# Adding the last two expert pairs' rows into the output with one-hot matrix products instead of through memory

## The chip, the cores and the metric

The kernel runs on one core of a Trainium2 chip. The metric is device time in microseconds of one execution. Five engines work side by side and meet at semaphores: PE (TensorE, matrix products into eight PSUM banks), DVE (VectorE), ACT (ScalarE), POOL (GpSimd) and SP (SyncE, which here only issues DMA transfers). ACT and POOL issue transfers too.

## The reference, cut to what matters

One layer of a streaming encoder: RMSNorm, one projection, two groups of attention heads, an output projection with residual, and then a mixture of experts with residual. The change lies in the last part. There are 640 tokens (512 + 128) of 1024 features and 32 experts of inner width 256; each token goes to two experts.

```python
weights = g_w * jax.nn.softmax(top_v, axis=-1)
expert_id = g_idx * EXPERTS_PER_GROUP + top_i
combine = jnp.sum(jax.nn.one_hot(expert_id, N_EXPERTS) * weights[..., None], axis=1)
y = jnp.zeros_like(hf)
for e in range(N_EXPERTS):
    ye = (jax.nn.silu(hf @ w_gate[e]) * (hf @ w_up[e])) @ w_down[e]
    y = y + combine[:, e:e + 1] * ye
...
y_p = y_p + hier_moe(rms_norm(y_p, norm2_gain[l]), *moe_w)
```

## The kernel before, in words

**Layout.** The tokens are five tiles of 128 (X[:, i, :], i = 0 to 4, one token on each partition). The experts are worked off in 16 pairs, numbered 0 to 15. An expert has 64 slots, so a pair fills the 128 partitions: expert 2p the lower 64, expert 2p+1 the upper 64. If an expert gets more than 64 tokens, a flag (ovf) sends all engines through a slow loop behind the pairs; otherwise they jump over it.

**A pair, step by step.** POOL gathers the pair's token rows from memory (L731, into xs). PE turns them (xs_tr, L2225), DVE copies them out with the norm's gain (xsT, L1669). gate_up (L2236) multiplies with the pair's gate and up weights into bank 2 or 3, ACT applies silu (L1062), DVE multiplies with the up half (hs, L1675), PE turns the result (hidden_tr, L2244), ACT copies it (hTs, L1066). down_proj (L2256) multiplies with the down weights into banks 4 and 5 (even pairs) or 6 and 7 (odd pairs); ACT copies that to ysb (L1077), and POOL scatters the rows of ysb to the places of their tokens in the memory tensor ye_dram (L719), which has two rows a token, one for each of its two experts.

**Order on PE.** In turn p of the loop (L2265 to L2275): gate_up(p), down_proj(p-1), xs_tr(p+1), hidden_tr(p), and for p from 5 to 14 twenty products with the identity whose result nobody reads (warm, L2207). So the down projection of a pair comes after the next pair's gate and up products, which cover its wait for silu, DVE and hTs. The last, down_proj(15), stands alone.

**Weights.** SP issues all weight loads on one queue (L552 to L559): 2 MB of gate and up weights and 1 MB of down weights an expert, into six buffers each. At the end of the queue stand, in this order, gate and up of experts 28 and 29, down of 26 and 27, gate and up of 30 and 31, and down of 28, 29, 30 and 31.

**The end.** When all 16 scatters have landed and all down projections are done, SP loads ye_dram in five transfers of 1 MB, one a token tile (yg, L586). For each tile DVE does X += weight * row twice (L1707, 128 x 1024 elements each), and ACT then issues the store of the tile (y_out, L1103).

## Time and profile before

| what | value |
|---|---|
| time of the runs (three) | median 668.17 us, 668.04 to 670.61 |
| profiled execution, first to last instruction (span) | 668.4 us |
| granted TensorE clock over the span | 0.969 of full |
| PE busy | 601.0 us, 90% |
| DVE busy | 251.0 us, 38% |
| ACT busy | 191.9 us, 29% |
| POOL busy | 88.7 us, 13% |
| transfers | 166.52 MB, mean 249 GB/s |

The share of busy time is a mean over stages with different limits. PE's 90% holds the warm products too, which compute nothing. What the change is worth is read from the last 70 us, where the experts' stage ends and the output is summed and stored.

### The profile page before, as it was taken

To read this page: it belongs to the slowest core of one execution; us is meant where nothing else is said; L and a number is where in the kernel's file an instruction comes from. 1 tells how busy PE (TensorE), PEld (TensorE's weight loads), DVE (VectorE), ACT (ScalarE), POOL (GpSimd) and SP (SyncE) were. 2 spreads that over 40 slices of the span, in tenths; PEclk is the share of its full clock that TensorE was granted. 3 is DMA by queue.
4 is the path that set the end of the run, shared out by engine and by line. 5 is a ranking of instruction groups with operands and counts; after the bars stand their busy time and mean duration, and the time that the engine had idled before them with its cause. 6 is when DMAs were issued, how large, how long until landed. Compare 5 with 4: busy or idle time off the path is not lost.

```text
span 668.4 us, 9410 instructions
## 1 busy us (share of the span) xinstructions
PE 601.0 (90%) x3859; PEld 419.1 (63%) x3859; DVE 251.0 (38%) x536; ACT 191.9 (29%) x439; POOL 88.7 (13%) x125
## 2 busy tenths in 40 slices
PE   4999999999989899978999889999999999999920
PEld 4868787777878676665788773444555555555500
DVE  4733355737548356645334951111111111111106
ACT  4340724322334624547443310111111111111110
POOL 5000000011574200001000120121111111110010
PEclk9999999999999889999899899999999999999975
DMA  8120131111226490038599659999999999999448
GB/s 303 49 94 23 61 141 49 43 64 64 94 91 232 150 425 24 1 137 344 219 414 398 232 172 359 419 424 425 428 422 425 423 427 425 426 423 423 176 159 357
DMA packets 24348, 166.52 MB, mean 249 GB/s; under 512 B 4752, under 2 KB 5328, under 8 KB 11120
## 3 DMA queue, kind: packets, MB, share of 16 engines
q1 hardware_dynamic: 17264, 146.36, 54.4%
q0 software_dynamic: 6320, 16.92, 6.5%
q10 hardware_dynamic: 720, 2.62, 1.0%
q8 instruction: 32, 0.52, 0.3%
q14 instruction: 12, 0.10, 0.1%
HBM read 154.74 MB, written 17.43 MB: 258 GB/s over the span
## 4 chain that ended last, share of the span: by engine, by line
PE 70%; DMA 11%; DVE 7%; ACT 5%; issue 3%; POOL 2%; SPq 2%; POOLq 0%; ACTq 0%; DVEq 0%
PE twin L2236 14%; PE twin L1734 7%; PE twin L1736 7%; PE twin L1735 7%; PE twin L2256 7%; DMA edn<-in_w_dn 6%; PE twin L2207 5%; PE twin L1993 3%; PE twin L1994 3%; PE twin L1995 3%; DMA yg<-ye_dram 2%; PE twin L2225 2%; DMA X<-in_x 1%; PE twin L2074 1%; DVE xsT L1669 1%
## 5 line engine op out<-in xcount | busy, mean ns | idle before, releaser
L2236 PE MATMUL twin<-egu,xsT 128*64 128x512 f32 x512 | 113.4, 595 | 7.1 <-DVE xsT L1669 5.2
L1734 PE MATMUL twin<-wH,hH 128*128 128x512 f32 x240 | 97.4, 406 | 0.0
L1736 PE MATMUL twin<-wH,hL 128*128 128x512 f32 x240 | 94.0, 392 | 0.0
L1735 PE MATMUL twin<-wL,hH 128*128 128x512 f32 x240 | 93.9, 391 | 0.0
L2236 PEld LDWEIGHTS twin<-egu,xsT 128*64 128x64 f32 x512 | 40.6, 137 | 68.8 <-issue 68.2
L1675 DVE TENSOR_TENSOR hs<-sil,twin 128x256 f32<-128x256 f32 x16 | 6.7, 421 | 161.1 <-ACT sil L1062 161.1
L2256 PE MATMUL twin<-edn,hTs 128*64 128x512 f32 x256 | 58.1, 593 | 1.8 <-ACT hTs L1066 1.1
L2207 PE MATMUL twin<-ident 128*128 128x128 f32 x484 | 58.2, 281 | 0.0
L2207 PEld LDWEIGHTS twin<-ident 128*128 128x128 f32 x484 | 56.9, 197 | 0.0
L1062 ACT ACTIVATE sil<-twin 128x256 f32<-128x256 f32 x16 | 6.1, 384 | 163.3 <-PE twin L2236 163.3
L1734 PEld LDWEIGHTS twin<-wH,hH 128*128 128x128 f32 x240 | 45.4, 189 | 10.7 <-issue 1.8
L1736 PEld LDWEIGHTS twin<-wH,hL 128*128 128x128 f32 x240 | 45.2, 188 | 9.8
L1735 PEld LDWEIGHTS twin<-wL,hH 128*128 128x128 f32 x240 | 45.4, 189 | 8.4
L2256 PEld LDWEIGHTS twin<-edn,hTs 128*64 128x64 f32 x256 | 20.4, 137 | 36.5 <-issue 35.2
L1129 DVE SCALAR_TENSOR_TENSOR wL<-win,colt,wH 128x512 fp32r<-128x512 f32 x48 | 40.3, 900 | 5.4 <-ACT wH L761 5.4
L1669 DVE TENSOR_TENSOR xsT<-twin,colt 128x512 f32<-128x512 f32 x32 | 20.6, 686 | 50.1 <-PE twin L2225 50.1
L731 POOL DMA_INDIRECT xs<-hn_dram,idx x16 | 16.1, 1007 | 173.5 <-ACT ysb L1077 152.3
L761 ACT ACTIVATE wH<-win,colt 128x512 fp32r<-128x512 f32 x48 | 30.7, 717 | 8.5 <-DMA win<-in_w_main 8.5
L1077 ACT ACTIVATE ysb<-twin 128x512 f32<-128x512 f32 x32 | 17.4, 595 | 50.8 <-PE twin L2256 50.8
L898 ACT ACTIVATE E<-twin,nm 128x128 f32<-128x128 f32 (+3 forms) x32 | 16.6, 524 | 30.9 <-DVE nm L1354 30.9
L656 POOL TENSOR_TENSOR zV<-zK 128x512 f32<-128x512 f32 x5 | 5.3, 1053 | 145.3 <-ACT zK L785 145.3
L719 POOL DMA_INDIRECT ye_dram<-ysb,dst x16 | 16.1, 1005 | 53.0 <-ACT ysb L1077 49.4
(318 smaller groups left out, 841.4 us busy)
## 6 DMA issues: line engine op xcount, KB each, us to landing
egu<-in_w_gu SPq DMA_DIRECT2D x32, 2048.0 KB, 35.2
edn<-in_w_dn SPq DMA_DIRECT2D x32, 1024.0 KB, 38.7
win<-in_w_main SPq DMA_DIRECT2D x12, 1024.0 KB, 5.1
Kc<-in_cache_kt SPq DMA_DIRECT2D x8, 1024.0 KB, 8.1
Vc<-in_cache_v SPq DMA_DIRECT2D x8, 1024.0 KB, 7.8
X<-in_x SPq DMA_DIRECT2D x10, 512.0 KB, 8.1
yg<-ye_dram SPq DMA_DIRECT2D x5, 1024.0 KB, 8.9
woin<-in_w_out SPq DMA_DIRECT2D x3, 1024.0 KB, 5.1
```

Of the source, the lines that this page charges most:

```text
L761: act.activation(wH[k][:, o], win[k][:, o], ACT.Copy, scale=g1[:, 4 * k + s:4 * k + s + 1]).then_inc(wH_ready, 1)
L1129: dve.scalar_tensor_tensor(out=wL[k][:, o], in0=win[k][:, o], scalar=g1[:, 4 * k + s:4 * k + s + 1], in1=wH[k][:, o].bitcast(F32), op0=ALU ...
L1669: dve.tensor_tensor(xsT[q][:, 4 * hf:4 * hf + 4, :], bank[hf][:, :].rearrange("p (c s) -> p c s", c=4), bc(g2[:, 4 * hf:4 * hf + 4], [P, 4 ...
L1734: pe.matmul(bank[i][:, :], hH[:, d, i, :], wH[k][:, cs], start=(d == 0), stop=False)
L1735: pe.matmul(bank[i][:, :], hH[:, d, i, :], wL[k][:, cs], start=False, stop=False)
L1736: ins = pe.matmul(bank[i][:, :], hL[:, d, i, :], wH[k][:, cs], start=False, stop=(d == DC - 1))
L1993: pe.matmul(out, xH[i % 2][:, c, :], w_high, start=(c == 0), stop=False)
L1994: pe.matmul(out, xH[i % 2][:, c, :], w_low, start=False, stop=False)
L1995: ins = pe.matmul(out, xL[i % 2][:, c, :], w_high, start=False, stop=(c == H - 1))
L2207: pe.matmul(bank[b][:, 0:P], ident[:, :], ident[:, :], start=True, stop=True)
L2236: ins = pe.matmul(bank[2 + q][CAP * j:CAP * j + CAP, :], xsT[q][:, c, j * CAP:(j + 1) * CAP], egu[places[j]][:, c, :], start=(c == 0), sto ...
L2256: ins = pe.matmul(bank[4 + 2 * q + hf][CAP * j:CAP * j + CAP, :], hTs[q][:, f, j * CAP:(j + 1) * CAP], edn[places[j]][:, f, hf * 512:(hf + ...
```

## The change

The rows of pairs 14 and 15 (TURNED) no longer go through memory.

- For each of the two pairs and each token tile a 0/1 matrix OT (slots x tokens) is made during the loop, one of these ten in each of the turns 4 to 13: DVE builds the one-hot rows (L1736 to L1739 of the changed kernel), PE turns them (one_hot_tr), DVE writes OT and sums each slot's weight (wsl).
- Behind the down projection of such a pair ACT writes the weighted rows as yH, in the float32r format (rows_high), DVE the remainder as yL (rows_low), and PE multiplies OT with both (combine: for each tile and each half of 512 features a product with yH and one with yL into the same bank). DVE adds each result to X (y_add).
- On PE down_proj(14) and combine(0), the sums of pair 14, now stand ahead of gate_up(15); the warm products of turn 14 are gone. combine(1) stands at the end. To fit, SP issues the down weights of experts 28 and 29 before gate and up of 30 and 31.
- SP's loads of the rows (yg) wait for the scatters and down projections of pairs 0 to 13 only. Since rows of tokens that belong to pairs 14 and 15 are never written, POOL fills all of ye_dram with zeros early on (one transfer of 5.2 MB), and DVE waits for that before it first writes the tile that served as the zeros.
- The sum of the rows is shared out: for tiles 0 to 3 ACT scales the first row (y0_scaled), POOL adds it to X, DVE adds the second (y_rows); tile 4 is all DVE's.
- Semaphores are merged and some constants share space with OT; that changes no order.

On PE the end of the loop stood so before, from turn 14's gate_up (L2236) on; L2256 is down_proj, L2225 xs_tr, L2244 hidden_tr, L2207 warm:

```order
L2236 MATMUL twin<-egu,xsT 64x512 x16
L2256 MATMUL twin<-edn,hTs 64x512 x8
L2225 MATMUL twin<-ident,xs 128x128 x8
L2244 MATMUL twin<-ident,hs 128x128 x2
L2207 MATMUL twin<-ident 128x128 x20
L2236 MATMUL twin<-egu,xsT 64x512 x16
L2256 MATMUL twin<-edn,hTs 64x512 x8
L2244 MATMUL twin<-ident,hs 128x128 x2
L2256 MATMUL twin<-edn,hTs 64x512 x8
```

and in the changed kernel, from the same gate_up (now L2339; L2359 is down_proj, L2328 xs_tr, L2347 hidden_tr, L2387 and L2388 combine, nine more pairs of which follow the first at the "..."):

```order
L2339 MATMUL twin<-egu,xsT 64x512 x16
L2359 MATMUL twin<-edn,hTs 64x512 x8
L2328 MATMUL twin<-ident,xs 128x128 x8
L2347 MATMUL twin<-ident,hs 128x128 x2
L2359 MATMUL twin<-edn,hTs 64x512 x8
L2387 MATMUL twin<-yH,OT 128x512
L2388 MATMUL twin<-yL,OT 128x512
...
L2339 MATMUL twin<-egu,xsT 64x512 x16
L2347 MATMUL twin<-ident,hs 128x128 x2
L2359 MATMUL twin<-edn,hTs 64x512 x8
```

The second down projection moved ahead of the last gate_up, with the twenty products of combine(0) between them, and nothing stands any more between the last gate_up and the last hidden_tr.

On DVE the changed kernel ends so, from the last pair's gating (hs, L1721) on; L1753 is rows_low, L1761 y_add, L1800 y_rows (the skipped slow loop is at the "..."). Before, ten of the row sums (L1707) stood there alone:

```order
L1721 TENSOR_TENSOR hs<-sil,twin 128x256
L1753 SCALAR_TENSOR_TENSOR yL<-twin,sskq,yH 128x512 x2
L1779 TENSOR_LOAD ovf
...
L1800 SCALAR_TENSOR_TENSOR X<-yg,wk,X 128x1024 x3
L1761 TENSOR_TENSOR X<-X,twin 128x512 x2
L1800 SCALAR_TENSOR_TENSOR X<-yg,wk,X 128x1024
L1761 TENSOR_TENSOR X<-X,twin 128x512 x2
L1800 SCALAR_TENSOR_TENSOR X<-yg,wk,X 128x1024 x2
L1761 TENSOR_TENSOR X<-X,twin 128x512 x6
```

All row sums and all adds of combine(1) stand behind the last rows_low on DVE, in one line.

The diff, cut to what the prediction speaks of (wk holds the two weights of a token, Mp and rn its pairs and rounds, qk its slots):

```diff
+TURNED = (PAIRS - 2, PAIRS - 1)
+SCAT = PAIRS - len(TURNED)
+P_OH = 4
...
+        yH, yL = at("yH", 11 * KW, D, F32R), at("yL", 12 * KW, D, F32R)
+        ohA, ohB = at("ohA", 27 * KW + 768, P), at("ohB", 27 * KW + 768 + P, P)
...
+        OT = [at(f"OT{j}", ARENA + 5 * P * j, 5 * P, F32R) for j in range(2)]
...
+        def comb_bank(j, m):
+            return bank[m % 8 if j else (0, 1, 2, 4, 5)[m % 5]]
...
             for e in range(NBUF, NE + 2, 2):
+                if e == NE - 2:
+                    sp.wait_ge(dn_done, e // 2 - 3)
+                    down_of(e - 2)
+                    down_of(e - 1)
                 if e < NE:
                     sp.wait_ge(gu_done, e // 2 - 2)
                     gate_up_of(e)
                     gate_up_of(e + 1)
+                if e == NE - 2:
+                    continue
                 if e > NBUF:
                     sp.wait_ge(dn_done, e // 2 - 3)
                     down_of(e - 2)
...
-                sp.wait_ge(st_y[k], PAIRS // 2 * 16)
-            sp.wait_ge(dn_done, PAIRS)
+                sp.wait_ge(st_y[k], SCAT // 2 * 16)
+            sp.wait_ge(dn_done, SCAT)
             for i in range(NT):
...
+            pool.wait_ge(zeroed, 2)
+            pool.wait_ge(z_free, 1)
+            pool.dma_start(ye_dram.rearrange("(j p) d -> p j d", p=P),
+                           ATt[:, 0:D].unsqueeze(1).broadcast_to([P, 2 * NT, D])).then_inc(st_states, 16)
...
-                for p in range(PAIRS + (not first) - late, PAIRS):
+                for p in range(PAIRS + (not first) - late, SCAT if first else PAIRS):
                     scatter(p)
...
+            pool.wait_ge(ysum, 2 * NT)
+            for i in range(NP):
+                pool.wait_ge(y0_scaled, i + 1)
+                pool.tensor_tensor(X[:, i, :], X[:, i, :], yg[i][:, 0:D], ALU.add).then_inc(y0_ready, 1)
...
+            def rows_high(j):
+                p = TURNED[j]
+                act.wait_ge(dn_done, p + 1)
+                act.wait_ge(oh_ready, NT * (j + 1))
+                if j:
+                    act.wait_ge(comb_done, 2 * NT * j)
+                for hf in range(2):
+                    act.activation(yH[:, hf * 512:(hf + 1) * 512], bank[4 + 2 * (p % 2) + hf][:, :], ACT.Copy,
+                                   scale=wsl[:, j:j + 1]).then_inc(ysb_ready, 1)
             for p in range(PAIRS):
+                if p - 1 in TURNED:
+                    rows_high(0)
                 silu(0, p, p % 2)
-                if p:
+                if p and p - 1 not in TURNED:
                     rows(0, p - 1, (p - 1) % 2, p < 3)
                 hidden(0, p, p % 2)
-            rows(0, PAIRS - 1, 1, False)
+            rows_high(1)
...
+            for i in range(NP):
+                act.wait_ge(ld_x[i], 3 * 16)
+                act.activation(yg[i][:, 0:D], yg[i][:, 0:D], ACT.Copy, scale=wk[:, 0, i:i + 1]).then_inc(y0_scaled, 1)
             for i in range(NT):
-                act.wait_ge(ysum, 2 * (i + 1))
+                act.wait_ge(ysum, 2 * NT + 2 * (i + 1))
                 act.dma_start(y_out[i], X[:, i, :]).then_inc(st_out, 16)
...
+                if i == 0:
+                    dve.wait_ge(st_states, 16)
...
+            def row_weights():
+                for j, p in enumerate(TURNED):
+                    step(dve.tensor_scalar(wd[:, j], Mp[:, 0, :, :, p], 0.0, None, ALU.is_gt))
+                    step(dve.scalar_tensor_tensor(out=wd[:, j], in0=rn[:, :, :], scalar=0.0, in1=wd[:, j],
+                                                  op0=ALU.is_equal, op1=ALU.mult))
+                    step(dve.tensor_tensor(wd[:, j], wd[:, j], wk[:, :, :], ALU.mult))
+            def one_hot(m):
+                j, i = divmod(m, NT)
+                for k, t in enumerate((ohA, ohB)):
+                    ins = dve.tensor_scalar(t[:, :], iota128[:, :], qk[:, k, i:i + 1], wd[:, j, k, i:i + 1],
+                                            ALU.is_equal, ALU.mult)
+                step(ins)
+                dve.tensor_tensor(ohA[:, :], ohA[:, :], ohB[:, :], ALU.add).then_inc(oh_in, 1)
+                dve.wait_ge(oh_turned, m + 1)
+                dve.tensor_scalar(OT[j][:, i * P:(i + 1) * P], bank[0][:, 0:P], 0.0, None, ALU.not_equal)
+                ins = dve.tensor_reduce(wslp[:, j, i:i + 1], bank[0][:, 0:P], AX.X, ALU.add)
+                if i == NT - 1:
+                    step(ins)
+                    ins = dve.tensor_reduce(wsl[:, j:j + 1], wslp[:, j, :], AX.X, ALU.add)
+                ins.then_inc(oh_ready, 1)
+            def rows_low(j):
+                p = TURNED[j]
+                for hf in range(2):
+                    dve.wait_ge(ysb_ready, 2 * p + hf + 1)
+                    o = slice(hf * 512, (hf + 1) * 512)
+                    dve.scalar_tensor_tensor(out=yL[:, o], in0=bank[4 + 2 * (p % 2) + hf][:, :], scalar=wsl[:, j:j + 1],
+                                             in1=yH[:, o].bitcast(F32), op0=ALU.mult, op1=ALU.subtract
+                                             ).then_inc(yL_ready, 1)
+            def y_add(j, i, hf):
+                m = 2 * NT * j + 2 * i + hf
+                dve.wait_ge(comb_done, m + 1)
+                o = slice(hf * 512, (hf + 1) * 512)
+                dve.tensor_tensor(X[:, i, o], X[:, i, o], comb_bank(j, 2 * i + hf)[:, :], ALU.add).then_inc(ysum, 1)
             for p in range(PAIRS):
+                if p - 1 in TURNED:
+                    rows_low(0)
+                    for i in range(NT):
+                        for hf in range(2):
+                            y_add(0, i, hf)
                 gated(0, p, p % 2)
                 if p + 1 < PAIRS:
                     xsT_out(0, p + 1, (p + 1) % 2)
+                if p == P_OH:
+                    row_weights()
+                if 0 <= p - P_OH < 2 * NT:
+                    one_hot(p - P_OH)
+            rows_low(1)
...
+            def y_rows(i):
+                dve.wait_ge(ld_x[i], 3 * 16)
+                if i < NP:
+                    dve.wait_ge(y0_ready, i + 1)
+                for k in range(0 if i == NP else 1, 2):
+                    step(dve.scalar_tensor_tensor(out=X[:, i, :], in0=yg[i][:, k * D:(k + 1) * D],
+                                                  scalar=wk[:, k, i:i + 1], in1=X[:, i, :], op0=ALU.mult, op1=ALU.add))
+            y_rows(0)
+            y_rows(1)
+            y_rows(2)
             for i in range(NT):
-                dve.wait_ge(ld_x[i], 3 * 16)
-                for k in range(2):
-                    if 2 * i + k:
-                        dve.wait_ge(ysum, 2 * i + k)
-                    dve.scalar_tensor_tensor(out=X[:, i, :], in0=yg[i][:, k * D:(k + 1) * D],
-                                             scalar=wk[:, k, i:i + 1], in1=X[:, i, :], op0=ALU.mult,
-                                             op1=ALU.add).then_inc(ysum, 1)
+                if i in (1, 2):
+                    y_rows(i + 2)
+                for hf in range(2):
+                    y_add(1, i, hf)
...
+                    if isinstance(r, int) and hf == 0 and 0 <= p - 2 - P_OH < 2 * NT:
+                        pe.wait_ge(oh_ready, p - 2 - P_OH + 1)
...
+            def one_hot_tr(m):
+                pe.wait_ge(oh_in, m + 1)
+                pe.transpose(bank[0][:, 0:P], ohA[:, :], ident[:, :]).then_inc(oh_turned, 1)
+            def combine(j):
+                p = TURNED[j]
+                free = 8 if j else 5
+                pe.wait_ge(oh_ready, NT * (j + 1))
+                pe.wait_ge(ysb_ready, 2 * p + 2)
+                pe.wait_ge(yL_ready, 2 * j + 2)
+                if j:
+                    pe.wait_ge(ysum, 2 * NT)
+                else:
+                    pe.wait_ge(xsT_ready, 2 * PAIRS)
+                for m in range(2 * NT):
+                    i, hf = divmod(m, 2)
+                    if m >= free:
+                        pe.wait_ge(ysum, 2 * NT * j + m - free + 1)
+                    o = slice(hf * 512, (hf + 1) * 512)
+                    pe.matmul(comb_bank(j, m)[:, :], OT[j][:, i * P:(i + 1) * P], yH[:, o], start=True, stop=False)
+                    pe.matmul(comb_bank(j, m)[:, :], OT[j][:, i * P:(i + 1) * P], yL[:, o], start=False, stop=True
+                              ).then_inc(comb_done, 1)
             xs_tr(0, 0, 0, 0)
             for p in range(PAIRS):
+                if p - 1 in TURNED:
+                    down_proj(0, p - 1, (p - 1) % 2, *first_places(p - 1))
+                    combine(0)
                 gate_up(0, p, p % 2, *first_places(p))
-                if p:
+                if p and p - 1 not in TURNED:
                     down_proj(0, p - 1, (p - 1) % 2, *first_places(p - 1), first=p < 3)
                 if p + 1 < PAIRS:
                     xs_tr(0, p + 1, (p + 1) % 2, (p + 1) // 2)
                 hidden_tr(0, p, p % 2)
-                if 5 <= p < PAIRS - 1:
+                if 5 <= p < PAIRS - 2:
                     warm(20, 2 + (p + 1) % 2)
+                if 0 <= p - P_OH < 2 * NT:
+                    one_hot_tr(p - P_OH)
             down_proj(0, PAIRS - 1, 1, *first_places(PAIRS - 1))
...
+            combine(1)
```

## Rows read from the trace of the kernel before

**Rows 1.** Busy time by stage: stretch, its length, engines, PEclk, DMA share, GB/s

```profile
400.00:620.00 220.00, 213.25 (x1212) 113.08 (x1213) 24.45 (x44) 26.03 (x57) 26.86 (x27) 1.00 1.00 418
620.00:640.50 20.50, 19.38 (x110) 9.33 (x108) 1.53 (x3) 2.45 (x6) 1.96 (x2) 1.00 0.32 133
650.40:665.40 15.00, 0.00 (x0) 0.00 (x0) 12.85 (x10) 0.00 (x0) 0.00 (x0) 0.50 1.00 399
665.40:668.40 3.00, 0.00 (x0) 0.00 (x0) 0.00 (x0) 0.00 (x0) 0.00 (x0) 0.50 0.44 178
```

**Rows 2.** Chain that ended last: start, length in us, engine and line

```profile
475.90 7.02 PE twin L2236 x32
...
524.38 7.08 PE twin L2236 x32
...
608.67 7.09 PE twin L2236 x32
...
624.90 7.02 PE twin L2236 x32
...
636.82 3.68 PE twin L2256 x16
```

**Rows 3.** Timeline of the last two pairs: start, us, engine, line, idle before

```profile
620.47 0.38 ACT L1066 ACTIVATE hTs<-twin 128x256 f32<-128x256 f32 x1 [0.16 <-PE twin L2244]
...
631.97 0.39 ACT L1062 ACTIVATE sil<-twin 128x256 f32<-128x256 f32 x1 [11.11 <-PE twin L2236]
...
632.38 0.42 DVE L1675 TENSOR_TENSOR hs<-sil,twin 128x256 f32<-128x256 f32 x1 [11.28 <-ACT sil L1062]
...
635.28 0.44 PE L2244 MATMUL twin<-ident,hs 128*128 128x128 f32 x2
...
640.52 1.08 ACT L1077 ACTIVATE ysb<-twin 128x512 f32<-128x512 f32 x2 [3.75 <-PE twin L2256]
```

**Rows 4.** DMA to landing, down weights issued at 585.96, then scatter of 621.09

```profile
DMA to landing us min/median/max: 41.6/41.6/41.6
...
DMA to landing us min/median/max: 7.6/7.6/7.6
```

**Rows 5.** Timeline of PE in the projection: float32r products

```profile
20.00 0.39 PE L1735 MATMUL twin<-wL,hH 128*128 128x512 f32 x1
20.23 0.39 PE L1736 MATMUL twin<-wH,hL 128*128 128x512 f32 x1
```

**Rows 6.** Groups of DVE and ACT by form: count, busy us, mean ns

```profile
L1379 DVE SCALAR_TENSOR_TENSOR mixL<-twin,colt,mixH 128x512 fp32r<-128x512 f32 x5 | 3.7, 747 | 1.9 <-ACT mixH L923 1.9
...
L1707 DVE SCALAR_TENSOR_TENSOR X<-yg,wk,X 128x1024 f32<-128x1024 f32 x10 | 12.8, 1285 | 19.7 <-DMA yg<-ye_dram 19.3
...
L923 ACT ACTIVATE mixH<-twin,colt 128x512 fp32r<-128x512 f32 x5 | 3.4, 686 | 0.0
...
L1023 ACT ACTIVATE hn<-X,r 128x1024 f32<-128x1024 f32 x5 | 5.7, 1147 | 3.3 <-DVE r L1482 3.3
```

**Rows 7.** Timeline of DVE in the output projection and the router

```profile
376.21 1.28 DVE L1463 TENSOR_TENSOR X<-X,twin 128x512 f32<-128x512 f32 x2
...
379.89 0.21 DVE L1582 TENSOR_TENSOR cmpr<-rk,thr 128x54 f32<-128x54 f32 x1
```

**Rows 8.** Timeline of POOL and DVE, 191 to 210 us

```profile
191.25 4.02 POOL L656 TENSOR_TENSOR zV<-zQ 128x512 f32<-128x512 f32 x4
...
202.42 6.41 DVE L1337 TENSOR_TENSOR zQ<-zQ,rkq 128x512 f32<-128x512 f32 x5
...
202.59 7.14 POOL L675 TENSOR_TENSOR zGR<-zGR,ro 128x512 f32<-128x512 f32 x5 [2.53 <-DVE ro L1334]
```

**Rows 9.** Line L1208, first writes of AT: ns min/median/max, first to last start

```profile
L1208 DVE COPY_PREDICATED AT<-tri,twin x20: 289/296/306, 112.3 to 149.1; 128x128 f32<-128x128 uint32 x20
```

**Rows 10.** Busy time by stretch around a pause of PE

```profile
228.00:230.00 2.00, 0.65 (x9) 0.51 (x8) 2.00 (x3) 1.98 (x3) 1.37 (x2) 1.00 0.60 215
...
232.00:234.00 2.00, 2.00 (x7) 1.52 (x7) 1.22 (x5) 0.67 (x4) 0.00 (x0) 0.50 0.94 330
```

132 lines of the change are left out of this document (70 added, 62 removed).

## The prediction

> **What bounds the kernel now.** I read the stages first. From 400 to 620 us the transfers run without a gap (DMA share 1.00, 418 GB/s) and PE is busy 213 of 220 us: the weights set the pace and PE keeps up. From 620 to 640.5 the transfers fall to 0.32 while PE works on; from 650.4 to 665.4 they are full again with PE idle and DVE adding; the last 3.0 us are the last store [rows 1]. The chain of waits then shows PE going from product to product through the last pairs: gate_up(14) starts at 608.67, gate_up(15) at 624.90, down_proj(15) at 636.82 and ends at 640.50 [rows 2]. I call that end D. Behind it come ACT's copy [rows 3], the last scatter, the loads of ye_dram and the sums: 668.4 - 640.5 = 27.9 us in which PE does nothing. So the time is D plus a tail, and the change alters both.
>
> **Earlier stages.** The zeros for ye_dram are 5.24 MB, which no row before shows being stored; at the 418 GB/s of rows 1 they take 12.5 us. POOL issues them after the first projection tile is copied out. DVE waits for them before its first write of AT, at 112.3 us [rows 9]; the weight loads they run beside are each 1 MB. Bounds: nothing, or 4 us, a third of the 12.5, if a weight load came late by that much. I take 0: that first tile is one of thirty, and AT is written after half of them.
>
> **Making OT, turns 4 to 13.** PE gains one 128 x 128 transposition a turn: hidden_tr's two take 0.44 us [rows 3], so one 0.22, and 0.25 with the hand-over. In turn 4, which has no warm products, PE must also wait until DVE has made the weights and the first one-hot tile: six tiny operations of 0.21 us and three larger of about 0.3, each with a wait, some 2.3 us (the tiny ones [rows 7]). Is that covered? Where PE is alone in setting the pace a turn takes (524.38 - 475.90)/3 = 16.16 us. From gate_up(6) at 475.90 eight such turns would reach 605.2, but gate_up(14) started at 608.67 [rows 2], so PE lost 3.5 us waiting for weights. The addition is 2.3 + 10 x 0.25 = 4.8 us. It uses up the 3.5 and leaves PE 1.3 us late. Bounds: 0, if turn 4's wait is taken up as the weights were, and 2.5, if the 3.5 us were not slack of the last turns.
>
> **The order on PE in the last turn.** Before, the warm products covered the time from 620.4 to 624.9. Now down_proj(14) starts when hTs(14) is there, 620.47 + 0.38 = 620.9 [rows 3]. Its weights: down of 28 was issued at 585.96 and landed 41.6 us later, at 627.6 [rows 4], and that of 29 follows by 2.5 us (1 MB at 418 GB/s); both stand now ahead of two loads of 2.1 MB, 10.0 us, so they land by 617.6 and 620.1, in time. It ends at 620.9 + 3.65 = 624.55, by the 3.68 of rows 2.
> Then a pause. ACT's two halves of yH: 0.69 us, the second 0.6 later [rows 3, 6], done at 625.9. DVE's yL: 0.75 each [rows 6], the second after ACT's second, done at 626.65. PE idles 2.1 us.
> combine(0): twenty products. Two of the same size and format follow each other by 0.23 us [rows 5], so 4.6 us for twenty. DVE's ten adds follow each other by 0.6 (1.28 for two [rows 7]); with five banks the tenth pair of products waits for the fifth add, which ends at 627.5 + 4 x 0.6 + 0.7 = 630.6; so combine(0) ends at 631.1. The weights of gate_up(15) now stand behind two more loads of 1 MB and come 5.0 us later; before they were there by 624.90, so now by 629.9, 1.2 us ahead of need. It ends at 631.1 + 7.1 = 638.2 [rows 2].
> Now nothing covers pair 15's wait for silu 0.39, gating 0.42, turning 0.44 and hTs 0.38 [rows 3], with four hand-overs of 0.06: 1.9 us. down_proj(15) runs from 640.1 to 643.75. D is 3.25 us later by order alone, and with the 1.3 from above 4.55: D = 645.05.
>
> **The tail.** What goes: the last scatter, the wait for it and the loads behind it. The loads are issued when the scatter of pair 13 has landed, 621.09 + 7.6 = 628.7 [rows 4], plus 1.3; they take 12.5 us and two thirds of the bandwidth between 620 and 640.5 is free [rows 1], so all five are there by about 645 to 648 and the first, which is wanted first, by 638. Hidden. What comes, in us after D:
> - ACT writes yH until 1.3. Only then, in its order, does it scale tile 0's first row: 128 x 1024 from SBUF, 1.15 [rows 6], done at 2.5, the others 1.1 apart.
> - POOL adds it to X. Four products of 128 x 512 took it 4.02 us [rows 8], so an add of 1024 takes 2.0: tile 0 at 4.55.
> - DVE's y_rows, 1.29 each [rows 6], wait for POOL tile by tile, and both read X and the loaded rows from SBUF. Where they did this before, they held each other up: DVE's five operations of 512 with two SBUF inputs took 6.41 us beside POOL's five in 7.14 [rows 8], 1.43 a pair instead of 1.0 and 0.6 side by side. So 2.9 us for a pair of 1024, and three pairs follow tile 0: 4.55 + 8.7 = 13.3, and y_rows(2) is done 0.3 later at 13.6.
> - Then DVE alone: y_add of tile 0 1.3, y_rows(3) 1.3, tile 1 1.3, y_rows(4) twice 1.3, and the six adds of tiles 2 to 4 at 0.6: 10.2. That is 23.8. combine(1)'s products need 4.6 us from 2.2 on and the last two banks free after tile 0's adds; they lie beside this.
> - The last store 3.0 [rows 1].
> Sum 26.8, against 27.9 before: 1.1 us gained, since a chain through three engines takes the place of the loads.
> The Trainium skill, page "SBUF — State Buffer", section "Who interferes with whom", says that a VectorE instruction with two SBUF inputs and a GpSimd instruction that reads SBUF exclude each other, the second waiting until the first is through. The trace agrees in part, with 1.43 us a pair: less than the 1.65 of strict turns, more than the 1.0 of free running. By strict turns the three pairs take 3 x 3.3 = 9.9 us, and the sum would be 1.2 longer; that lies at the upper end of the forecast's own range.
>
> **Sum.** 668.4 + 1.3 (pace) + 3.25 (order) - 1.1 (tail) = 671.85 for an execution like the profiled one. Its span is 0.2 above the median of the runs, so I predict 671.6, 3.4 us or half a per cent over the median. About 0.5% is what a measurement of this kernel can tell from no change, so this case lies on the line to slower.
>
> **Rivals.**
> (a) POOL and DVE don't hold each other up. Then y_rows(2) needs only POOL's third add at 8.6 and ends at 9.9 instead of 13.6: 3.7 less, 667.9. For it: y_rows needs only every other 2 us of DVE, so it could fall between POOL's reads; against: DVE's five in 6.41 [rows 8]. This is the side of not slower; with PE on time as well (c) it would be 666.6. It decides if y_rows(0) ends within 2 us of its start.
> (b) PE's clock falls in the pause. The rows show a pause of PE inside 228 to 230 (busy 0.65 of 2.00 us), and from 232 on the granted clock at 0.50, the lower of its two levels, 1.2 GHz [rows 10]. The new pause of 2.1 us before combine(0) is about as long. Products then follow each other by 0.46 instead of 0.23, combine(0) becomes PE's instead of DVE's and takes 9.2 if all of it is slow; with gate_up(15) partly slow as well I take 2.5 us: 674.1. It decides if the new pause lowers the clock as that one did; the warm products that kept PE busy here are gone. Against: between 400 and 620 PE is idle 6.75 us in all, in short pieces, and the clock stays at 1.00 [rows 1].
> (c) The pace is no loss: the transposition is short and PE waits for the weights as before. 671.6 - 1.3 = 670.3.
> (d) The change doesn't do what it says: the loads of rows don't run ahead, because they stand behind the weights on the same queue or because the scatter of 13 lands late. The first is wanted at D + 1.3; they would have to be 8 us late to matter, then the tail is the old one and the time 668.2 + 4.55 = 672.7.
>
> **Chances.** Forecast 0.37 (its own range 670.5 to 672.8), (a) 0.23, (b) 0.18, (c) 0.12, (d) 0.05, and 0.05 for a tail shorter than I can price. Slower by over 0.5% means above 671.5: half of the forecast, (b), (d) and a little of (a): 0.43. Within 0.5%: the other half, (c) and most of (a): 0.43. Faster, below 664.8: what is left, 0.14, from (a) with a pace on time and shorter operations than the nearest rows. The range reaches from 665.0, 2.9 below (a), to 675.5, 1.4 above (b), which leaves 2 in 10 outside.
>
> **What will show it.** The start of gate_up(15): 632.4 (624.9 before). D: 645.05. DVE's three first y_rows longer than 1.29 each, or with gaps for POOL, and ended 13.6 after D. The granted clock after down_proj(14): 1.00, or 0.50 by (b). gate_up(5) about 2.5 us later against gate_up(4) than before, and gate_up(14) at 610.0. The store of the last tile 23.8 after D. I am wrong if the tail behind D is under 23 us, if D is under 643, or if the projections before 112 us wait for weights.

## The result, and the profile after

| | before | changed |
|---|---|---|
| median of four runs each, side by side | 669.39 us (668.04 to 671.31) | 677.25 us (674.47 to 678.78) |
| profiled execution: device time, span | about 670.4 (worked out), 668.4 us | 675.92, 674.1 us |

The time of the profiled execution before was not noted with its span. In every execution of that kernel that has both, the time is 1.9 to 2.1 us above the span, so it was about 670.4.

The ratio is 1.0101, with a 95% interval from 1.0068 to 1.0135: the change makes the kernel 1% slower. (The ratio is estimated from all the runs; the two medians alone give 1.0117.) The forecast was 671.6 us, with a range up to 675.5; the median lies above that range, and 5.65 us above the forecast. Six more runs of the same kernel, shown below, gave 1.0108 (1.0074 to 1.0141).

First the stages of the changed kernel, to be held against [rows 1] (stretch, its length, PE, PEld, DVE, ACT and POOL busy, PEclk, DMA share, GB/s):

```profile
400.00:620.00 220.00, 213.60 (x1212) 109.13 (x1214) 38.73 (x101) 25.23 (x55) 27.02 (x27) 0.99 1.00 418
620.00:645.94 25.94, 21.62 (x100) 9.28 (x96) 9.18 (x15) 3.50 (x7) 0.98 (x1) 1.00 0.71 290
645.94:661.00 15.06, 3.87 (x16) 2.93 (x16) 11.36 (x6) 5.42 (x6) 11.29 (x4) 0.77 0.01 4
661.00:670.90 9.90, 2.07 (x4) 1.16 (x4) 9.78 (x13) 0.00 (x0) 0.00 (x0) 0.50 0.42 170
670.90:674.10 3.20, 0.00 (x0) 0.00 (x0) 0.00 (x0) 0.00 (x0) 0.00 (x0) 0.50 0.73 294
```

The loads of the rows have left the tail: DMA share 0.01 from 646 to 661, where [rows 1] had 1.00, and 0.71 in place of 0.32 beside the last pairs. But DVE, with POOL in the first half, works until 24.9 us behind D, so the tail is as long as it was: 28.1 us in place of 27.9.

The chain of waits (start, length, engine and line) answers to [rows 2]:

```profile
496.47 7.02 PE twin L2339 x32
...
610.35 7.02 PE twin L2339 x32
617.37 3.43 PE twin L2359 x16
620.80 1.02 PE twin L2328 x8
622.52 3.68 PE twin L2359 x16
626.22 0.70 ACT yH L1116
626.94 1.42 DVE yL L1753 x2
633.42 7.04 PE twin L2339 x32
642.28 3.68 PE twin L2359 x16
```

The reader finds the three terms here. Gate_up(14) starts at 610.35 (608.67 before). Down_proj(14) now stands ahead of gate_up(15), then PE waits for ACT and DVE, then come the twenty products, and gate_up(15) starts at 633.42 (624.90 before). D, the end of down_proj(15), is 642.28 + 3.68 = 645.96 (640.50 before): 5.5 us later.

The tail in the timeline of ACT, DVE and POOL, to be held against [rows 6, 8]:

```profile
645.99 1.26 ACT L1116 ACTIVATE yH<-twin,sskq 128x512 fp32r<-128x512 f32 x2 [3.75 <-PE twin L2359]
647.14 4.26 ACT L1144 ACTIVATE yg<-yg,wk 128x1024 f32<-128x1024 f32 x4
...
650.94 9.88 DVE L1800 SCALAR_TENSOR_TENSOR X<-yg,wk,X 128x1024 f32<-128x1024 f32 x3 [2.83 <-POOL X L775]
660.85 1.28 DVE L1761 TENSOR_TENSOR X<-X,twin 128x512 f32<-128x512 f32 x2
662.06 1.28 DVE L1800 SCALAR_TENSOR_TENSOR X<-yg,wk,X 128x1024 f32<-128x1024 f32 x1
...
667.21 3.68 DVE L1761 TENSOR_TENSOR X<-X,twin 128x512 f32<-128x512 f32 x6
...
648.44 11.29 POOL L775 TENSOR_TENSOR X<-X,yg 128x1024 f32<-128x1024 f32 x4 [24.75 <-ACT yg L1144]
```

Three y_rows beside POOL take 9.88 us, 3.29 each; the same operation alone, from 662.06, takes 1.28. The single instructions show how the two share the time:

```profile
653.14 3.31 POOL L775 TENSOR_TENSOR X<-X,yg 128x1024 f32<-128x1024 f32 x1
654.30 3.24 DVE L1800 SCALAR_TENSOR_TENSOR X<-yg,wk,X 128x1024 f32<-128x1024 f32 x1
656.42 3.32 POOL L775 TENSOR_TENSOR X<-X,yg 128x1024 f32<-128x1024 f32 x1
657.58 3.24 DVE L1800 SCALAR_TENSOR_TENSOR X<-yg,wk,X 128x1024 f32<-128x1024 f32 x1
```

They end at 656.45, 657.54, 659.74 and 660.82: each y_rows 1.08 or 1.09 us after POOL's add, and the next add 2.20 us after that. They take turns, 3.28 us a pair.

The same look at the kernel before, inside the stretch of [rows 8]:

```profile
204.42 1.52 DVE L1337 TENSOR_TENSOR zQ<-zQ,rkq 128x512 f32<-128x512 f32 x1
205.35 1.49 POOL L675 TENSOR_TENSOR zGR<-zGR,ro 128x512 f32<-128x512 f32 x1
205.86 1.52 DVE L1337 TENSOR_TENSOR zQ<-zQ,rkq 128x512 f32<-128x512 f32 x1
206.80 1.49 POOL L675 TENSOR_TENSOR zGR<-zGR,ro 128x512 f32<-128x512 f32 x1
```

These end at 205.94, 206.84, 207.38 and 208.29: DVE about 0.55 us after POOL, POOL 0.90 after DVE. That is also turn by turn, 1.45 us a pair.

In this profile the part before 400 us has nothing of the loss: the store of zeros took 19.9 us to land, the first write of AT is at 112.5 us (112.3 in [rows 9]), and gate_up(0) starts at 400.13, where it was 400.04.

### The profile page after: what moved, and what is told of

Read it like the earlier page. It is cut to its first block, busy times and chain, and to the rows that moved or that the text cites. A ratio compares the mean times of both kernels' runs of the same rounds, so it can differ in the third digit from the quotient of the medians.

```text
span 674.1 us, 9523 instructions
## 1 busy us (share of the span) xinstructions
PE 608.5 (90%) x3869; PEld 418.6 (62%) x3869; DVE 280.9 (42%) x614; ACT 196.4 (29%) x443; POOL 99.2 (15%) x128
## 4 chain that ended last, share of the span: by engine, by line
PE 76%; DVE 10%; ACT 5%; issue 3%; POOL 3%; DMA 2%; SPq 0%; DVEq 0%; ACTq 0%; POOLq 0%
PE twin L2339 17%; PE twin L2359 8%; PE twin L1835 7%; PE twin L1836 7%; PE twin L1837 7%; PE twin L2308 7%; PE twin L2094 3%; PE twin L2095 3%; PE twin L2096 3%; DVE X L1800 2%; PE twin L2328 2%; DMA X<-in_x 1%; DVE xsT L1715 1%; PE twin L2030 1%; POOL zK L687 1%
## 5 line engine op out<-in xcount | busy, mean ns | idle before, releaser
L2339 PE MATMUL twin<-egu,xsT 128*64 128x512 f32 x512 | 115.1, 602 | 4.4 <-DVE xsT L1715 4.4
L2339 PEld LDWEIGHTS twin<-egu,xsT 128*64 128x64 f32 x512 | 38.0, 138 | 70.6 <-issue 70.5
L2359 PE MATMUL twin<-edn,hTs 128*64 128x512 f32 x256 | 57.9, 593 | 0.9 <-ACT hTs L1095 0.9
L1721 DVE TENSOR_TENSOR hs<-sil,twin 128x256 f32<-128x256 f32 x16 | 6.7, 422 | 114.8 <-ACT sil L1091 114.8
L2308 PE MATMUL twin<-ident 128*128 128x128 f32 x444 | 53.9, 282 | 0.0
L2308 PEld LDWEIGHTS twin<-ident 128*128 128x128 f32 x444 | 52.6, 198 | 0.0
L2359 PEld LDWEIGHTS twin<-edn,hTs 128*64 128x64 f32 x256 | 19.2, 137 | 35.9 <-issue 34.4
L1106 ACT ACTIVATE ysb<-twin 128x512 f32<-128x512 f32 x28 | 15.2, 596 | 42.7 <-PE twin L2359 42.7
L2328 PEld LDWEIGHTS twin<-ident,xs 128*128 128x128 f32 x128 | 13.7, 140 | 13.4 <-issue 12.2
## 6 DMA issues: line engine op xcount, KB each, us to landing
ye_dram<-AT POOLq DMA_DIRECT2D x1, 5120.0 KB, 19.9
```

Of the source, the lines that this page charges most:

```text
L2308: pe.matmul(bank[b][:, 0:P], ident[:, :], ident[:, :], start=True, stop=True)
L2328: ins = pe.transpose(bank[hf][:, c * P:(c + 1) * P], xs[q][:, (4 * hf + c) * P:(4 * hf + c + 1) * P], ident[:, :])
L2339: ins = pe.matmul(bank[2 + q][CAP * j:CAP * j + CAP, :], xsT[q][:, c, j * CAP:(j + 1) * CAP], egu[places[j]][:, c, :], start=(c == 0), sto ...
L2359: ins = pe.matmul(bank[4 + 2 * q + hf][CAP * j:CAP * j + CAP, :], hTs[q][:, f, j * CAP:(j + 1) * CAP], edn[places[j]][:, f, hf * 512:(hf + ...
```

## The experiments

In the profiles of these kernels gate_up(0) starts anywhere from 396 to 401 us (at 400.15 and 396.22 in two profiles of one kernel, the one with the zeros alone), so the table counts from there. It is worked out, to about 0.1 us, from the profiled execution of each kernel: starts of gate_up(0) and gate_up(14), end of down_proj(15) (D), span. Medians and ratios are over all runs.

| kernel | gate_up(0) to gate_up(14) | gate_up(14) to D | D to end | median | ratio to before |
|---|---|---|---|---|---|
| before | 208.6 | 31.8 | 27.9 | 668.4 to 669.4 | 1 |
| changed | 210.2 | 35.6 | 28.1 | 677.25 | 1.0101 |
| changed, again | 209.5 | 37.1 | 28.2 | 677.30 | 1.0108 |
| all sums on DVE | 211.3 | 35.6 | 25.0 | 671.07 | 1.0043 |
| shorter turns | 209.4 | 37.3 | 28.1 | 676.64 | 1.0119 |
| old order | 208.5 | 31.1 | 33.9 | 674.63 | 1.0088 |
| early sums | 211.4 | 35.6 | 20.4 | 668.69 | 0.9997 |
| filled pause | 209.0 | 35.7 | 28.2 | 674.32 | 1.0071 |
| both pauses filled | 208.8 | 35.7 | 28.1 | 674.60 | 1.0079 |
| late loads | 208.5 | 37.2 | 32.8 | 680.60 | 1.0170 |
| old order, merged | 210.0 | 31.2 | 23.8 | 665.76 | 0.9919 |
| the same, diagonal tiles | 210.2 | 31.1 | 22.7 | 662.76 | 0.9899 |

**All sums on DVE.** The theory was: D is later by order, and the tail gains nothing because its sums go through three engines that hold each other up. The rival: DVE's own length is what counts, and ACT and POOL do relieve it.

```diff
-            for i in range(NP):
-                act.wait_ge(ld_x[i], 3 * 16)
-                act.activation(yg[i][:, 0:D], ...).then_inc(y0_scaled, 1)
...
-                pool.tensor_tensor(X[:, i, :], X[:, i, :], yg[i][:, 0:D], ALU.add).then_inc(y0_ready, 1)
...
-                for k in range(0 if i == NP else 1, 2):
+                for k in range(2):
```

> All ten row sums are DVE's again (128 x 1024, 1.29 us each); ACT scales nothing and POOL adds nothing in the tail; the order on PE, the loads and the one-hot products stay. Theory (the tail is long because the sums go through ACT, POOL and DVE in turn, and POOL and DVE hold each other up): behind rows_low, at D + 2.5, DVE has 10 x 1.29 + 10 x 0.61 = 19.0 us of work without a wait, then the store of 2.9: the tail falls from 28.15 to about 24.5, the span from 674.1 to about 670.5, and the time lies within 0.5% of the kernel before. D stays at 646. Rival (hold-up does not matter, DVE's own length does): ACT and POOL had taken four of the ten sums, 4 x 1.29 = 5.2 us, off DVE, so taking them back makes it up to 5 us longer: span 676 to 679.

DVE's timeline in this kernel:

```profile
644.90 1.41 DVE L1746 SCALAR_TENSOR_TENSOR yL<-twin,sskq,yH 128x512 fp32r<-128x512 f32 x2 [5.39 <-ACT yH L1112]
646.63 7.89 DVE L1791 SCALAR_TENSOR_TENSOR X<-yg,wk,X 128x1024 f32<-128x1024 f32 x6 [0.33 <-issue]
```

Six sums in 7.89 us, 1.31 each: DVE does both rows of three tiles in less than it took for one row of each beside POOL. The tail is 25.0 us, 3.1 shorter, and the ratio falls to 1.0043 (1.0018 to 1.0068). The rival falls: four operations fewer on DVE cost more than they saved. Part of the gain is the 2.83 us that DVE no longer waits for POOL's first add. But the kernel stays above the one before, so the tail is not the whole loss.

**Shorter turns.** The weights of the slots are made in turn 2, and each turn has one warm product less.

```diff
-                if p == P_OH:
+                if p == P_OH - 2:
                     row_weights()
...
-                    warm(20, 2 + (p + 1) % 2)
+                    warm(19, 2 + (p + 1) % 2)
```

> The six tiny operations on the weights of the slots are made in turn 2 in place of turn 4, and each turn has 19 warm products in place of 20. Theory (the pace is a small part, 1.6 us at gate_up(14)): gate_up(14) starts at about 608.7 in place of 610.3, held there by the weights as in the kernel before, and the time falls by 1.5 to 2 us. Rival (pace with the clock it costs is most of the loss): without the wait of PE in turn 4 the granted clock does not fall at 463 us either, nor later, and the time falls by 4 us or more, to that of the kernel before plus 2.

Not a microsecond was won (1.0119, from 1.0092 to 1.0145), so neither the theory's gain nor the rival's came. Its chain of waits leaves PE in the middle of the turns:

```profile
532.85 4.74 SPq L537
537.64 3.30 SPq L540
540.98 42.11 DMA edn<-in_w_dn
...
609.73 7.09 PE twin L2339 x32
```

PE is early now and waits for a down load of 42.11 us; gate_up(14) comes 209.4 us after gate_up(0), where it was 208.6 before the change. So the weights set the floor. Where the clock did not fall and no weight came late (old order, late loads), PE reached gate_up(14) at 208.5 without any shortening of the turns, and the pace of PE is worth nothing. That the clock did not fall at 463 us was as the rival said, but it fell later, as the table shows between gate_up(14) and D: that is taken up under the clock, below.

**Old order.** PE's and the loads' order of before, combine(0) behind down_proj(15), yH and yL twice.

```diff
-                if p - 1 in TURNED:
-                    down_proj(0, p - 1, (p - 1) % 2, *first_places(p - 1))
-                    combine(0)
...
             down_proj(0, PAIRS - 1, 1, *first_places(PAIRS - 1))
+            combine(0)
```

> The order on PE of the kernel before (gate_up(15), down_proj(14), hidden_tr(15), down_proj(15), with the warm products of turn 14) and its order of loads; combine(0) stands behind down_proj(15), each of the two pairs has its own yH and yL, and DVE's adds of combine(0) stand behind both rows_low; ACT's scaling, POOL's adds and the early loads of rows stay. Rival (the order on PE is the loss): D returns to about 642 and the time falls by 4 us. Theory (the order only moves work: ten adds of DVE, 6.1 us, lay ahead of gate_up(15) and come back behind D): D 642, the first POOL add at about 648.5 as it was, and the time stays within 1.5 us of the changed kernel's.

D comes back by 4.5 us against gate_up(14) (31.1 for 35.6), and the tail grows by 5.8. Two lines of DVE and POOL show where it went:

```profile
642.28 6.06 DVE L1752 TENSOR_TENSOR X<-X,twin 128x512 f32<-128x512 f32 x10
...
648.43 11.28 POOL L769 TENSOR_TENSOR X<-X,yg 128x1024 f32<-128x1024 f32 x4 [26.00 <-DVE X L1752]
```

POOL's first add starts at 648.43; in the changed kernel it was 648.44. The ten adds of pair 14, which the new order hides beside gate_up(15), take 6.06 us behind D here. The time is 1.0088 (1.0055 to 1.0121), within the interval of the changed kernel. So the order is no loss by itself that these runs can tell: it buys 6 us of DVE for 4 us of PE, and the tail spends both.

**Early sums.** As all sums on DVE, and the first six stand ahead of rows_low(1).

```diff
+            for i in range(3):
+                y_rows(i)
+            with dve.If(dve.value_load(ovf[0:1, 0:1]) < 1):
+                rows_low(1)
```

> As the run with all row sums on DVE, and the sums of tiles 0 to 2 stand ahead of rows_low(1) on DVE, so that they start when the rows land and not behind D. Theory (the rows lie in SBUF from 637 to 648 us and nobody sums them, because every sum stands behind D in DVE's order; what ends the kernel is DVE's queue): D stays at 646, rows_low(1) ends at 648, behind it stand 4 sums of 1.29 and ten adds of 0.61, 11.3 us, and the store 2.9: span about 662, that is 12 us below the changed kernel and 6 below the kernel before. Rival (the end is set by D and what PE still has to do, or by the loads of rows landing late): span not under 668.

Half a miss. The time falls to that of the kernel before (0.9997), but not by the 12 us that I had written:

```profile
643.03 0.42 DVE L1714 TENSOR_TENSOR hs<-sil,twin 128x256 f32<-128x256 f32 x1 [5.49 <-ACT sil L1087]
644.19 7.89 DVE L1789 SCALAR_TENSOR_TENSOR X<-yg,wk,X 128x1024 f32<-128x1024 f32 x6 [0.73 <-issue]
```

The sums start at 644.19 and not at 637, since in DVE's order the gating of pair 15 (hs) stands ahead of them, and that waits for gate_up(15): 5.49 us of idle DVE that the new order on PE causes. The expectation had overlooked this wait.

**The changed kernel again, and the clock.** Rival (b) of the prediction was a fall of the clock in the pause before combine(0).

> The changed kernel once more, word for word, as the measure for the others of this row of runs. Its four runs so far lay between 674.5 and 678.8 us, with granted clocks of 0.963 to 0.973, so about 676.5 with both kinds among them.

In the first profile there was no such fall, but another, that the prediction had not named, behind the stall of turn 4 (2.96 us in which PE waits for DVE to make the first one-hot tile). Busy time by stretch, the changed kernel first:

```profile
459.00:462.00 3.00, 0.09 (x1) 0.10 (x1) 2.61 (x11) 0.36 (x1) 2.01 (x2) 1.00 1.03 440
463.00:466.40 3.40, 3.40 (x10) 0.98 (x8) 0.00 (x0) 0.00 (x0) 0.00 (x0) 0.51 1.01 422
...
628.60:632.00 3.40, 3.40 (x15) 2.81 (x16) 2.65 (x5) 0.00 (x0) 0.00 (x0) 1.00 0.21 88
```

and the same kernel in the second profile:

```profile
463.00:466.40 3.40, 3.40 (x18) 1.15 (x16) 0.00 (x0) 0.00 (x0) 0.00 (x0) 1.00 0.98 407
...
625.80:627.70 1.90, 0.00 (x0) 0.00 (x0) 1.24 (x2) 1.20 (x2) 0.00 (x0) 1.00 0.30 125
627.80:631.10 3.30, 2.98 (x7) 2.43 (x8) 1.48 (x4) 0.00 (x0) 0.00 (x0) 0.50 0.23 94
```

PE does next to nothing from 459 to 462 in the first, and behind it ten products pass in 3.4 us in place of 18, at the lower level. In the second the same stall of 2.96 us is followed by 1.00, and the fall comes behind the pause of combine(0). The table shows the price: where the clock fell behind turn 4 (changed, all sums on DVE, early sums), gate_up(14) is 1.6 to 2.8 us late; where it fell in the pause (changed again, shorter turns, late loads), gate_up(14) to D is 37.1 to 37.3 in place of 35.6. Each of these six profiles has one of the two, and none has both. Not all of the lateness of gate_up(14) is the clock's: weights that came late make it differ without any fall, from 208.5 to 210.0 in the changed versions (merged has 210.0), and in the kernel before from 208.6 to 209.7 (a profile with the zeros). The fall itself is seen nearer by: gate_up(6) starts 80.0 us after gate_up(0) in the first profile and 78.3 in the second, 1.7 us later.

A pause does not always lower the clock. The stall of 2.96 us was followed by the lower level in four of nine profiles (the three named and the diagonal tiles), the pause of 2.43 us in three of six. What decides it is not shown.

**Filled pause, and both pauses filled.** Warm products stand in the pause, then in the stall too.

```diff
                 pe.wait_ge(oh_ready, NT * (j + 1))
+                if j == 0:
+                    warm(11, 3)
...
+                if p == P_OH:
+                    warm(10, 2 + (p + 1) % 2)
```

> Eleven pairs of products with the identity whose result nobody reads, 2.5 us at 0.11 a product, fill PE's pause of 2.43 us between down_proj(14) and combine(0). Theory (the order and the tail make the loss; in the profiled execution the granted clock stayed at 1.00 through this pause): the time stays within 0.3% of the changed kernel's, 0.1 us later if anything. Rival (in other executions the clock falls in this pause and combine(0) and gate_up(15) run at half of it; the runs of clock 0.963, 2.7 us longer, are those): these runs go, the spread shrinks and the median falls by 1 to 2.6 us.

> As the run with eleven pairs of unread products in the pause before combine(0), and ten more pairs, 2.2 us, in the stall of turn 4 (2.96 us), so that neither of the two new pauses of PE is left. Theory (the two pauses cost the clock some of the executions: a fall behind turn 4, 3.4 to 6.8 us at the lower level, and a fall behind down_proj(14), 3.4 us, 1.4 us of time): gate_up(5) at the full clock in the profile, gate_up(14) at 208.6 after gate_up(0), where the weights hold it, D 244.3 after it, and a median of 0.5 to 1.5 us below that of the run with the first filling alone, at a ratio of about 1.005. Rival (the falls are of the executions, not of the pauses): the same spread and median as the changed kernel.

The pause in the profile of the first:

```profile
622.40:624.80 2.40, 2.40 (x23) 2.40 (x23) 1.41 (x2) 1.27 (x2) 0.00 (x0) 1.00 0.32 135
624.80:628.00 3.20, 3.20 (x17) 2.66 (x16) 2.47 (x5) 0.00 (x0) 0.00 (x0) 1.00 0.24 100
```

PE is busy throughout, the clock stays up, and gate_up(14) to D is 35.7 in both; in the profiles whose pause passed without a fall it was 35.6. With both filled no fall is left between 400 and 640 us in the profile: gate_up(14) at 208.8 and D 244.5 us behind gate_up(0), 0.2 from what was written beforehand, against 245.8 and 246.6 in the two profiles of the changed kernel. The ratios fall to 1.0071 (1.0044 to 1.0099) and 1.0079 (1.0051 to 1.0107). So in the profiles the falls cost 1.3 to 2.1 us at D. But the rest of the rivals' signs did not come. The spread did not shrink: the nine runs with the pause filled lie between 671.6 and 678.4 us, the longest of them at a mean clock of 0.963, and the ten with both filled between 669.7 and 677.4, against 674.0 to 678.6 for the six of the changed kernel. The second filling did not save more. And the intervals of these ratios overlap with the changed kernel's. That the fillings keep the clock up is seen in one profile each and fits; with falls behind only some of the unfilled pauses it is not proved, and what makes the longest executions is not shown.

**Late loads.** The loads of the rows wait for all down projections.

```diff
-            sp.wait_ge(dn_done, SCAT)
+            sp.wait_ge(dn_done, PAIRS)
```

> The only edit: the loads of the rows wait for all sixteen down projections, as they did before, in place of fourteen. Theory (the early loads are hidden and are what the tail of the changed kernel lives on): they are issued at D + 0.2, the first lands some 6 us later at about 652.5, ACT, POOL and DVE start 4 to 5 us later, the others land 2.5 apart, faster than the 3.3 of a pair: the time rises by 4 to 5 us, to 681. Rival (the rows of tile 0 are wanted no sooner, since ACT, POOL and DVE wait for others behind D): no more than 1 us later.

```profile
649.72 1.15 ACT L1144 ACTIVATE yg<-yg,wk 128x1024 f32<-128x1024 f32 x1 [4.53 <-DMA yg<-ye_dram]
...
651.02 11.31 POOL L775 TENSOR_TENSOR X<-X,yg 128x1024 f32<-128x1024 f32 x4 [30.99 <-ACT yg L1144]
```

ACT waits 4.53 us for the first rows, and the tail is 4.7 us longer, as expected. So rival (d) does not hold: the loads do run ahead, and that part of the change is worth 4.7 us.

**The kernel before with the zeros alone**, run in two rows of twelve:

```diff
+            pool.wait_ge(at_zero, 2)
+            pool.wait_ge(z_free, 1)
+            pool.dma_start(ye_dram..., ATt[:, 0:D]...).then_inc(st_zero, 16)
...
+                if i == 0:
+                    dve.wait_ge(st_zero, 16)
```

> The kernel before with one part of the change alone: POOL's early store of 5.2 MB of zeros into ye_dram, and DVE's wait for it ahead of its first write of AT. Every row of ye_dram is written over later, so the output is the reference's. Theory (the zeros cost nothing; in the profiled executions gate_up(0) starts at 400.13 with them and at 400.04 without): the same time as before, ratio 1.000 within 0.003. Rival (the zeros hold up weight loads or the gating of the clock in the first 100 us, and part of the loss in the medians, which is 1.5 to 2 us larger than that of the profiled executions, comes from there): slower by 1.5 us or more.

> The kernel before with the store of zeros once more, since its first twelve runs left it open: ratio 1.0019, from 0.9995 to 1.0042. Theory (the zeros cost nothing): over both rows of runs the interval holds 1.000 and the estimate falls towards it. Rival (the zeros shift the odds of the slower kind of early stage and cost about 1.3 us): again 1.002 or more.

The ratios are 1.0019 (0.9995 to 1.0042) and 0.9999 (0.9974 to 1.0025). The first left the rival open, the second does not bear it out. The mean of all 24 runs with the zeros is 669.6 us and that of the 80 runs of the kernel before 669.1, so a cost of the zeros is not shown, and one of about 1 us is not excluded.

**Old order, merged.** If DVE's queue sets the end, DVE must have less to do and start sooner. The old order lets pair 15's gating be done early; one bank takes the products of both pairs, so ten adds go.

```diff
+                    for w, t in enumerate((yH, yL)):
+                        ins = pe.matmul(bank[m % 8][:, :], OT[j][:, i * P:(i + 1) * P],
+                                        t[j][:, hf * 512:(hf + 1) * 512], start=(j + w == 0), stop=(j + w == 2))
...
+            for j in range(2):
+                y_rows(j)
+                with dve.If(dve.value_load(ovf[0:1, 0:1]) < 1):
+                    rows_low(j)
```

> The old order on PE and of the loads; yH and yL apart for each pair; for each tile and half one bank takes four products (two of pair 14, two of pair 15), so DVE adds ten times in place of twenty; all row sums are DVE's, those of tiles 0 and 1 ahead of rows_low(1), and since the gating of pair 15 is done at 633 in this order, they can start when the rows land, at about 637. Theory (DVE's queue behind the landing rows sets the end): D 642; from 637.4 DVE has 10 x 1.29 + 2 x 1.41 + 10 x 0.61 = 21.8 us and two jumps of 0.5, so it ends at 660, span about 663, some 5 us below the kernel before for executions with like early stages, a ratio of about 0.992. Rival (the rows land too late to be summed before D, so the sums start at D + 4 as before the change): D + 4 + 19 + 3 = 668, no gain.

```profile
633.95 0.42 DVE L1705 TENSOR_TENSOR hs<-sil,twin 128x256 f32<-128x256 f32 x1 [11.28 <-ACT sil L1081]
639.08 2.60 DVE L1776 SCALAR_TENSOR_TENSOR X<-yg,wk,X 128x1024 f32<-128x1024 f32 x2 [4.70 <-DMA yg<-ye_dram]
...
647.88 5.24 DVE L1776 SCALAR_TENSOR_TENSOR X<-yg,wk,X 128x1024 f32<-128x1024 f32 x4
...
656.99 4.87 DVE L1745 TENSOR_TENSOR X<-X,twin 128x512 f32<-128x512 f32 x8
```

Now DVE waits for the rows themselves (4.70 us, until 639.08, which is 1.7 later than written) and then works almost without a gap until 661.9. The ratio is 0.9919 (0.9887 to 0.9951), the 0.992 that was written: faster than both kernels. Several things changed at once here (the order, the merged products, all sums on DVE and earlier), and no run tells how the gain divides among them.

**The same with diagonal tiles.** Three of the ten row sums become float32 products of PE.

```diff
+ONPE = ((0, 3), (0, 4), (1, 4))
...
+                                pe.matmul(bank[m % 8][:, :], dg[n][:, :],
+                                          yg[i][:, k * D + hf * 512:k * D + (hf + 1) * 512],
+                                          start=(n < 2), stop=False)
```

> The version with the old order and merged products, with three of the ten row sums (the first row of tile 3, both rows of tile 4) taken from DVE: PE multiplies a 128 x 128 diagonal tile of the weights with the loaded rows, in float32, into the same bank as the one-hot products, and rows_low(0) stands ahead of the first row sums. Theory (DVE's queue sets the end there, 639.1 to 661.9 without a gap over 0.5 us, while PE is idle from 655): DVE is relieved of 3 x 1.3 = 3.9 us and gets three small operations of 0.2 in its idle time; PE gets six products of about 0.9, 5.3 us, which end before DVE does: 3 to 4 us less than that version, a ratio of about 0.987. Rival (PE becomes the bound, since the float32 products wait for the last rows to land at 649 and for banks that DVE frees at 651): the same time as that version.

The median is 3.0 us lower, 662.76, at 0.9899 (0.9870 to 0.9927); the intervals of the two versions overlap. In the profile, the slowest of its six runs (666.45), the rival shows as well:

```profile
655.44 0.69 DVE L1748 TENSOR_TENSOR X<-X,twin 128x512 f32<-128x512 f32 x1 [0.18 <-PE twin L2369]
658.08 0.69 DVE L1748 TENSOR_TENSOR X<-X,twin 128x512 f32<-128x512 f32 x1 [1.96 <-PE twin L2369]
660.72 0.69 DVE L1748 TENSOR_TENSOR X<-X,twin 128x512 f32<-128x512 f32 x1 [1.95 <-PE twin L2369]
```

At the end DVE now waits for PE, whose clock was at 0.50 from 647.8 to 651.2.

## Why the prediction was wrong

Forecast were 3.45 us over the kernel before (1.3 pace, 3.25 order, -1.1 tail). The two profiles of the changed kernel, counted from gate_up(0), give 5.6 and 6.5, the ratios 6.8 and 7.2, and the medians side by side 7.9. Two steps failed by more than half a microsecond in the profile of the result: the price of a pair of POOL's add and y_rows in the tail, and the clock, which the sum left out. Of the 5.65 us by which the median missed the forecast, 1.2 is its base (668.17 us from three runs, 669.39 side by side), 2.1 lies in the terms below (5.6 for 3.45 in the profile of the result), and 2.3 is not in that profile and stays open.

- **Earlier stages: right as far as is known.** The row of AT shows nothing, and the runs with the zeros alone show no cost, though they don't exclude about 1 us. The zeros took 19.9 us to land for the 12.5 of the forecast, without holding up that row.
- **Order: right in its mechanism, short by 0.5 us.** 35.6 - 31.8 = 3.8 for 3.25. The pause is 2.43 us for 2.1, combine(0) 4.7 for 4.5. What the step did not say is that the same order hides ten adds of DVE, which the old order pays behind D.
- **Pace: the total near by luck, the step wrong.** The prediction took half of hidden_tr's 0.44 us in [rows 3] for one more transposition, and 0.25 a turn with the hand-over. But 0.44 is the length of two products that overlap, not of two steps. The turns of the changed kernel take (610.35 - 496.47)/7 = 16.27 us for 16.16, so the addition is 0.11 a turn. The stall of turn 4 was sized well (gate_up(5) came 2.4 us later behind gate_up(4) than before, for 2.5). Together that is 3.4 us for 4.8, which the 3.5 us of waiting for weights cover: PE alone loses nothing, and without a fall of the clock gate_up(14) came from 0.2 us early to 1.4 late, by the weights. The 1.6 us of the profile come from what the prediction left out, the lower clock behind turn 4's stall (1.7 us at gate_up(6)); behind it the turns follow each other at 16.27 without a wait for weights.
- **The clock: rival (b), given 18 in 100.** A fall of the clock behind a new pause was in both profiles of the changed kernel, and in all six profiles that have both pauses; it costs 1.5 to 2.8 us. The failed step is that the sum had no term for it, and that the rival named one of the two pauses only. In the profile of the result the pause before combine(0), which (b) named, passed at 1.00. What [rows 10] showed, a fall behind a pause of about 2 us, is no rule: pauses of 2.4 to 3.0 us were followed by it in seven of fifteen cases.
- **Tail: the term of the wrong sign.** Predicted 26.8, measured 28.1. From the end of POOL's first add to the end of the third y_rows it took 9.98 us for 9.05, which is 0.9 of the 1.3; POOL's first add took 2.4 for 2.0, the last store 3.2 for 3.0, and DVE's queue between them 10.1 for 10.2. The failed step is the 2.9 us a pair, the 1.43 of [rows 8] doubled; measured are 3.28. The prediction read those rows as an overlap (1.43 instead of 1.65), but the single instructions above show turns there too. The 1.65 used the length of another operation of POOL (L656, a square); in L675 POOL multiplied by ro, a few values repeated, and its turn was 0.90 us. Doubled that is 1.80, while the add of two full tiles takes 2.20; DVE's turn did double, from 0.55 to 1.08. The Trainium skill, page "SBUF — State Buffer", section "Who interferes with whom", says that a VectorE instruction with two SBUF inputs and a GpSimd instruction that reads SBUF exclude each other. The trace agrees at both sizes, with the 1.08 and 2.20 us at 1024 and the 0.55 and 0.90 at 512. Rival (a), that the two don't hold each other up, falls with the same rows.
- **The subtraction of 0.2 us** took a span for a device time: a span lies 1.9 to 2.1 us below the time, so the profiled execution, at about 670.4, was some 2.2 us above the median. The result of the sum is not touched by it, since 668.17 + 3.45 is 671.6 too.

What the prediction lacked as a whole was the question that the experiments answer: behind D everything is one queue of eighteen operations on DVE, fed by four of POOL's, while the rows already lie in SBUF. Taking the loads off the path gained 4.7 us, but the sums that had waited for them, and ten adds of combine(1), then stood there.

Still open: the 2.3 us by which the medians lie further apart than the two kernels' profiles, the exact share of the clock in them, and why a fall behind turn 4 and one in the pause never came together in one profile.

## What to carry to other kernels

When a transfer is taken off the path, write down the queue of the engine that consumes it, operation by operation, from the last wait to the end: the gain is what that queue gets shorter, and it is realised only if its operations also move ahead of the wait. Sharing elementwise work between DVE and POOL on the same SBUF tiles can cost more than leaving it all on DVE: price a pair at nearly the sum of the two (here 3.28 us, where they take 1.28 and 2.40 alone), and take both from operations of the same form. And give each new pause of PE a term for the clock that may fall behind it.

## What was not expected of the hardware

- DVE's 128 x 1024 operation with two SBUF inputs took 1.28 to 1.30 us alone and 3.24 to 3.32 us beside POOL's adds of the same size, each ending 1.08 us after POOL's: six sums alone (7.89 us) were faster than three beside POOL (9.88 us).
- In six of six profiles with two new pauses of PE, 3.4 us or more at a granted clock of 0.50 followed behind one of them and not the other. Where only the stall of turn 4 was left, with the same 2.96 us, that came in one profile of four.
- Float32r and float32 products went into the same bank in one accumulation; a float32 product of 128 x 512 took 0.86 us, a float32r product 0.23.
